# A three-block language-model kernel: bias rows on 128 partitions in the opening, two output banks in mlstm, earlier constants for the third block

**Profile.** The page is one execution under the profiler, slowest core; times in us unless marked ns, Lnnn a source line. Parts: engine busy times, 40 slices in busy tenths (PEclk is TensorE's granted clock), DMA queues, the critical chain, the costliest instruction groups (busy, mean ns, idle before and its releaser), DMA issues. The chain is left out here.

```text
span 3755.7 us, 56986 instructions
## 1 busy us (share of the span) xinstructions
PE 3377.5 (90%) x24046; PEld 2765.4 (74%) x24046; DVE 2021.5 (54%) x3289; ACT 1225.3 (33%) x2135; POOL 201.8 (5%) x171
## 2 busy tenths in 40 slices
PE   7786999987999999889899998987699699999998
PEld 6775888955888888657677776865578487878886
DVE  4665564555255344486646777355746445465342
ACT  4442232345324233213433222233422224333231
POOL 3212320010000000000000000000100020000000
PEclk9987998988999999995799999998899889999999
DMA  3443112200322322420022322312022002232221
GB/s 116 128 131 88 32 32 84 98 1 26 99 95 91 101 90 90 127 74 25 29 72 80 101 85 89 102 56 89 24 84 93 6 2 96 77 109 91 100 96 56
DMA packets 99397, 287.83 MB, mean 77 GB/s; under 512 B 19674, under 2 KB 23898, under 8 KB 97096
## 3 DMA queue, kind: packets, MB, share of 16 engines
q1 hardware_dynamic: 94064, 270.35, 22.4%
q10 hardware_dynamic: 5080, 13.83, 1.4%
HBM read 264.22 MB, written 19.89 MB: 76 GB/s over the span
## 5 line engine op out<-in xcount | busy, mean ns | idle before, releaser
L233 PE MATMUL acc<-h_hi,whi 128*128 128x512 f32 x1992 | 800.6, 402 | 73.2 <-DVE wlo L425 50.8
L233 PE MATMUL acc<-h_hi,wlo 128*128 128x512 f32 x1992 | 791.2, 397 | 0.0
L233 PE MATMUL acc<-h_lo,whi 128*128 128x512 f32 x1928 | 769.4, 399 | 0.0
L233 PEld LDWEIGHTS acc<-h_hi,whi 128*128 128x128 f32 x1992 | 378.9, 190 | 183.4 <-DVE wlo L425 52.9
L331 DVE TENSOR_TENSOR wlo<-wbuf,whi 128x1024 fp32r<-128x1024 f32 (+3 forms) x277 | 318.5, 1150 | 271.4 <-ACT whi L249 269.0
L233 PEld LDWEIGHTS acc<-h_hi,wlo 128*128 128x128 f32 x1992 | 379.0, 190 | 87.7
L233 PEld LDWEIGHTS acc<-h_lo,whi 128*128 128x128 f32 x1928 | 367.1, 190 | 86.4 <-issue 2.9
L249 ACT ACTIVATE whi<-wbuf 128x1024 fp32r<-128x1024 f32 (+3 forms) x277 | 274.6, 991 | 346.7 <-PE acc L233 322.8
L233 PE MATMUL acc<-arena_round,whi 128*128 128x512 f32 x736 | 236.3, 392 | 4.8 <-DVE arena_round L391 4.8
L331 DVE TENSOR_TENSOR wlo<-ahead,whi 128x1024 fp32r<-128x1024 f32 (+3 forms) x132 | 152.3, 1154 | 139.9 <-ACT whi L249 139.1
L249 ACT ACTIVATE whi<-ahead 128x1024 fp32r<-128x1024 f32 (+3 forms) x132 | 131.4, 995 | 173.6 <-PE acc L233 173.6
(11 more groups left out here) (744 smaller groups left out, 6282.1 us busy)
## 6 DMA issues: line engine op xcount, KB each, us to landing
wbuf<-in_mlp_out SPq DMA_DIRECT2D x46, 512.0 KB, 3.3
wbuf<-in_mlp_in SPq DMA_DIRECT2D x45, 512.0 KB, 3.3
wbuf<-in_w_gates SPq DMA_DIRECT2D x38, 512.0 KB, 3.3
wbuf<-in_ffn_up SPq DMA_DIRECT2D x29, 512.0 KB, 3.4
wbuf<-in_w_qkv SPq DMA_DIRECT2D x23, 512.0 KB, 3.4
rwkv_factors<-factors SPq DMA_DIRECT2D x8, 1320.0 KB, 4.9
ahead<-in_mlp_in SPq DMA_DIRECT2D x19, 512.0 KB
wbuf<-in_w_rwkv SPq DMA_DIRECT2D x18, 512.0 KB, 4.7
```

Of the source, the lines that this page charges most:

```text
L233: mm = nc.tensor.matmul(acc[t % NB][:, 0:T], wt[s % ring][:, k - a, :], xt, start=(kx == 0 and q == 0), stop=(kx == job.K - 1 and q == 2))
```

**Old kernel.**

- time, median of 3: 3765.92 us
- the profiled execution's own time: 3757.46 us
- its span: 3755.7 us
- TensorE busy: 3377.5 us (90%)
- VectorE busy: 2021.5 us (54%)
- ScalarE busy: 1225.3 us (33%)
- moved by DMA: 287.83 MB, 77 GB/s

**Reference program.**

```python
def rms_norm(x, w, eps=NORM_EPS):                 # opens the first block
    xf = x.astype(jnp.float32)
    y = xf * lax.rsqrt(jnp.mean(xf * xf, axis=-1, keepdims=True) + eps)
    return (y * w.astype(jnp.float32)).astype(x.dtype)
...
def head_bias(dist):                              # second block, 8 heads
    bb = rel_bias[t5_bucket(dist)].astype(jnp.float32)
    return bb.reshape(dist.shape + (g, hpg)).transpose(2, 3, 0, 1)
...
def mlstm_chunk(carry, xs):                       # third block, 4 heads of 128
    C, n, m = carry
    q, k, v, li, lf = xs
    causal = jnp.tril(jnp.ones((CHUNK, CHUNK), dtype=bool))
    b = jnp.cumsum(lf, axis=-1)
    D = jnp.where(causal, b[..., :, None] - b[..., None, :] + li[..., None, :], -jnp.inf)
    inter = b + m[..., None]
    m_t = jnp.maximum(inter, jnp.max(D, axis=-1))
    P = jnp.exp(D - m_t[..., None]) * jnp.einsum('bhtk,bhsk->bhts', q, k)
    w_inter = jnp.exp(inter - m_t)
    num = jnp.einsum('bhts,bhsv->bhtv', P, v) + w_inter[..., None] * jnp.einsum('bhtk,bhkv->bhtv', q, C)
    den = jnp.sum(P, axis=-1) + w_inter * jnp.einsum('bhtk,bhk->bht', q, n)
    h = num / jnp.maximum(jnp.abs(den), jnp.exp(-m_t))[..., None]
    ...
    return (C, n, m_new), h

def reference(...):
    x = first_block(x, ...)
    x = second_block(x, ...)
    return third_block(x, ...)
```

**Patch.** It has three parts. In `opening`, TensorE makes each of the eight bias rows on all 128 partitions, in two alternating buffers, ScalarE copies them to SBUF between its copies of the normalised input, and the opening stores them to DRAM itself; the broadcast stores in `rwkv_project` are gone. In `mlstm`, `ps_o` and `ps_d` have two banks each (`ps_v` shares the bank of `ps_e` to make room), and the division is cut into `floor` and `divide`, which VectorE issues inside the next head. The nine constants of the third block are loaded on ScalarE's queue during the second block's last chain, and the stage that loaded them is gone. Left out below are changed signatures and calls, and a few removed declarations.

```diff
--- before.py
+++ after.py
...
@@ -632,7 +631,6 @@
                     sp.dma_start(fac_scr[i], facs[i % 2][:]).then_inc(stored[i % 2], 16)
                     sp.dma_start(bonus_scr[:, i, :], bonuses[i % 2][:]).then_inc(stored[i % 2], 16)
                     sp.dma_start(gate_scr[:, i, :], gates[i % 2][:]).then_inc(stored[i % 2], 16)
-                    sp.dma_start(far[:, 16 * i:16 * i + 16, :], row[:].rearrange("h (a w) -> h a w", a=1).broadcast_to([8, 16, 640])).then_inc(far_out, 16)
                     if i + 2 < 8:
                         vectors(i + 2)
                 sp.dma_start(early[:, :, 0:RM], fac_scr[0, :, :, 0:RM]).then_inc(early_in, 16)
...
@@ -1907,21 +1904,22 @@
                 TT(self.a[:, i, :], self.a[:, i, :], self.rstd[:], ALU.mult).then_inc(self.norm_ready, 1)
 
 
-def opening(nc, a, c, both, x, h, row, near, first):
+def opening(nc, a, c, both, x, h, far, near, first):
 
 
     H = T1 // 2
-    W = row.shape[1]
+    W = far.shape[2]
     M = near.shape[1] * near.shape[2]
     names = CONSTANTS[0][2:3] + CONSTANTS[0][1:2] + CONSTANTS[1]
     with stage(nc) as s:
         w, sq, rstd = s.sb("norm_w", [P, 8]), s.sb("squares", [P, 8, T1]), s.sb("rstd", [P, T1])
         rb, rev, res = s.sb("rb", [33, 8]), s.sb("rev", [33, W]), s.sb("res", [33, M])
-        cmp_row = s.sb("cmp_row", [8, M])
-        acc, ps_r, ps_c = (s.ps(n, [P, 2, BANK]) for n in ("sum_squares", "ps_r", "ps_c"))
+        cmp_row, rows = s.sb("cmp_row", [8, M]), s.sb("rows", [P, 8, W])
+        acc, ps_c = (s.ps(n, [P, 2, BANK]) for n in ("sum_squares", "ps_c"))
+        ps_r = [s.ps("ps_r", [P, 2, BANK]) for _ in range(2)]
         x_in = [s.sem("x_in") for _ in range(8)]
-        ones_in, w_in, tables_in, first_in, const_in, filled, rows_ready, cmp_out, stored, squared, order, summed, mean_ready, root_ready = (
-            s.sem(n) for n in ("ones_in", "w_in", "tables_in", "first_in", "const_in", "filled", "rows_ready", "cmp_out", "stored",
+        ones_in, w_in, tables_in, first_in, const_in, filled, rows_ready, rows_out, cmp_ready, cmp_out, stored, squared, order, summed, mean_ready, root_ready = (
+            s.sem(n) for n in ("ones_in", "w_in", "tables_in", "first_in", "const_in", "filled", "rows_ready", "rows_out", "cmp_ready", "cmp_out", "stored",
                                "squared", "order", "summed", "mean_ready", "root_ready"))
         normed, hi_ready = s.sem("normed"), s.sem("hi_ready")
 
...
@@ -1941,22 +1939,31 @@
                 sp.wait_ge(cmp_out, 1)
                 sp.dma_start(near, cmp_row[:].rearrange("h (a c) -> h a c", a=16)).then_inc(stored, 16)
                 sp.wait_ge(first_in, 16)
+                for n in range(8):
+                    sp.wait_ge(rows_out, n + 1)
+                    sp.dma_start(far[n], rows[:, n, :]).then_inc(stored, 16)
                 sp.wait_ge(const_in, 16 * len(names))
-                sp.wait_ge(stored, 16)
+                sp.wait_ge(stored, 16 * 9)
 
             @block.tensor
             def _(pe):
                 pe.wait_ge(tables_in, 48)
                 pe.wait_ge(filled, 1)
-                for out, table, n in ((ps_r, rev, W), (ps_c, res, M)):
-                    for i in range(2):
-                        mm = nc.tensor.matmul(out[0:8, i, 0:n // 2], rb[:], table[:, i * n // 2:(i + 1) * n // 2], start=True, stop=True)
-                    mm.then_inc(rows_ready, 1)
+                for i in range(2):
+                    mm = nc.tensor.matmul(ps_c[0:8, i, 0:M // 2], rb[:], res[:, i * M // 2:(i + 1) * M // 2], start=True, stop=True)
+                mm.then_inc(cmp_ready, 1)
                 pe.wait_ge(ones_in, 16)
                 pe.wait_ge(order, 7)
                 for i in range(2):
                     mm = nc.tensor.matmul(acc[:, i, 0:H], c["ones"][:], sq[:, 0, i * H:(i + 1) * H], start=True, stop=True)
                 mm.then_inc(summed, 1)
+                for n in range(8):
+                    if n > 1:
+                        pe.wait_ge(rows_out, n - 1)
+                    for i in range(2):
+                        mm = nc.tensor.matmul(ps_r[n % 2][:, i, 0:W // 2], rb[:, n:n + 1].broadcast_to([33, P]), rev[:, i * W // 2:(i + 1) * W // 2],
+                                              start=True, stop=True)
+                    mm.then_inc(rows_ready, 1)
 
             @block.scalar
             def _(act):
...
@@ -1967,15 +1974,15 @@
                 for k in range(8):
                     act.wait_ge(x_in[k], 16)
                     copy(sq[:, k, :], x[:, k, :], ACT.Square).then_inc(squared, 1)
-                act.wait_ge(rows_ready, 1)
-                copy(row[:].rearrange("h (a w) -> h a w", a=2), ps_r[0:8, :, 0:W // 2], ACT.Copy)
-                act.wait_ge(rows_ready, 2)
+                act.wait_ge(cmp_ready, 1)
                 copy(cmp_row[:].rearrange("h (a w) -> h a w", a=2), ps_c[0:8, :, 0:M // 2], ACT.Copy).then_inc(cmp_out, 1)
                 act.wait_ge(mean_ready, 1)
                 copy(rstd[:], rstd[:], ACT.Sqrt).then_inc(root_ready, 1)
                 for k in range(8):
                     act.wait_ge(normed, k + 1)
                     copy(h[0][:, k, :], sq[:, k, :], ACT.Copy).then_inc(hi_ready, 1)
+                    act.wait_ge(rows_ready, k + 1)
+                    copy(rows[:, k, :].rearrange("p (a w) -> p a w", a=2), ps_r[k % 2][:, :, 0:W // 2], ACT.Copy).then_inc(rows_out, 1)
 
             @block.vector
             def _(dve):
...
@@ -2477,8 +2484,9 @@
         vt, mb, em = ([s.sb(n, [P, T2]) for _ in range(2)] for n in ("vt", "mb", "em"))
         ex, pt = ([s.sb(n, [P, T2]) for _ in range(2)] for n in ("ex", "pt"))
         den = s.sb("den", [P, T2])
-        ps_b, ps_e, ps_v, ps_o, ps_d = (s.ps(n, [P, BANK]) for n in ("ps_b", "ps_e", "ps_v", "ps_o", "ps_d"))
-        ps_k = [s.ps("ps_k", [P, BANK]) for _ in range(2)]
+        ps_b, ps_e = (s.ps(n, [P, BANK]) for n in ("ps_b", "ps_e"))
+        ps_v = ps_e
+        ps_k, ps_o, ps_d = ([s.ps(n, [P, BANK]) for _ in range(2)] for n in ("ps_k", "ps_o", "ps_d"))
         (col_ready, col_copied, b_ready, e_ready, v_ready, mb_ready, em_ready, v_copied, kq_ready, arg_ready, ex_ready, sig_ready, pt_ready, o_ready,
          done, order) = (s.sem(n) for n in (
              "col_ready", "col_copied", "b_ready", "e_ready", "v_ready", "mb_ready", "em_ready", "v_copied", "kq_ready", "arg_ready", "ex_ready",
...
@@ -2491,10 +2499,11 @@
                         pe.wait_ge(mb_ready, h)
                     nc.tensor.matmul(ps_b[:], c["head_sel"][:, h, :], rows[:, 1, :], start=True, stop=True).then_inc(b_ready, 1)
                     if h > 0:
-                        pe.wait_ge(em_ready, h)
+                        pe.wait_ge(v_copied, h)
                     nc.tensor.matmul(ps_e[:], c["head_sel"][:, h, :], rows[:, 2, :], start=True, stop=True).then_inc(e_ready, 1)
-                    if h > 0:
-                        pe.wait_ge(v_copied, h)
+
+                def values_by_token(h):
+                    pe.wait_ge(em_ready, h + 1)
                     for j in range(TN):
                         mm = nc.tensor.transpose(ps_v[:, j * P:(j + 1) * P], z[:, 8 + h, j * P:(j + 1) * P], c["ident"][:])
                     mm.then_inc(v_ready, 1)
...
@@ -2510,11 +2519,11 @@
                     g, n = TN * h + j, T2 - j * P
                     if j == 0:
                         pe.wait_ge(v_copied, h + 1)
-                        if h > 0:
-                            pe.wait_ge(done, h)
+                        if h > 1:
+                            pe.wait_ge(done, h - 1)
                     pe.wait_ge(pt_ready, g + 1)
-                    nc.tensor.matmul(ps_o[:, j * P:T2], vt[h % 2][:, j * P:(j + 1) * P], pt[g % 2][:, 0:n], start=(j == 0), stop=(j == TN - 1))
-                    nc.tensor.matmul(ps_d[:, j * P:T2], c["ones"][:], pt[g % 2][:, 0:n], start=(j == 0), stop=(j == TN - 1)).then_inc(o_ready, 1)
+                    nc.tensor.matmul(ps_o[h % 2][:, j * P:T2], vt[h % 2][:, j * P:(j + 1) * P], pt[g % 2][:, 0:n], start=(j == 0), stop=(j == TN - 1))
+                    nc.tensor.matmul(ps_d[h % 2][:, j * P:T2], c["ones"][:], pt[g % 2][:, 0:n], start=(j == 0), stop=(j == TN - 1)).then_inc(o_ready, 1)
 
                 for j in range(TN):
                     mm = nc.tensor.transpose(ps_b[:, 4 * j:4 * j + 4], rows[:, 0, j * P:(j + 1) * P], c["ident"][0:4, 0:4])
...
@@ -2522,6 +2531,7 @@
                 pe.wait_ge(col_copied, 1)
                 prelude(0)
                 scores(0, 0)
+                values_by_token(0)
                 scores(0, 1)
                 for h in range(4):
                     values(h, 0)
...
@@ -2532,6 +2542,7 @@
                         prelude(h + 1)
                     values(h, 2)
                     if h < 3:
+                        values_by_token(h + 1)
                         scores(h + 1, 0)
                     values(h, 3)
                     if h < 3:
...
@@ -2593,34 +2604,42 @@
```

(57 more changed lines are left out.)

**Effect.** The edit saved 1.5% of the run time.

The changed kernel takes 3709.33 us (median of 4, 3707.86 to 3713.41), the kernel before 3767.89 us in the same comparison (median of 4). The ratio is 0.9852, 95% interval 0.9836 to 0.9868: 58.6 us faster. The profiled executions, with spans of 3755.7 and 3706.9 us, lie 48.8 us apart.

A forecast was written before the change was run, and what follows sets the result against it. TensorE is busy for 90% of the span, but the change acts where it stands still, and VectorE bounds mlstm; mlstm -15, constants -7 and opening +5 sum to -17 us, so 3749 us, range 3739 to 3758.

The forecast's parts named there:

- The main cause, priced at zero: First block's projection: the eight broadcast stores leave it, and it didn't wait for them; no term in the sum.
- The opening: Opening: six of eight bias rows alternate with ScalarE's copies, TensorE speeds up late, next stage begins near 36: +5 us.
- The prediction's own other way out: Opening: TensorE runs all eight rows at the slow pace, with slow stores, +10 us; part of the 3769 us case.
- The constants: Hand-over to the third block: the loading stage goes, nine issues on ScalarE's queue should cost nothing; -7 us.
- mlstm: Third block's mlstm, bound by VectorE: with two banks the first weighting no longer stands behind the division; about -15 us.
- The two middle intervals: mlstm, the two intervals after the first hand-over: each falls by about 5.3 us, to some 12.5 us.
- The first hand-over: mlstm, from the first head to the next: should come 6.3 us earlier.
- the last head with the exposed division at its end: mlstm's last head takes over a division, mostly hidden by waits: 1.5 us given back; the last division stays exposed.
- the first step: First block's projection: the claim that it didn't wait for the eight broadcast stores, so their leaving got no term.

**Why the prediction was wrong.**

The prediction was 3749 us, range 3739 to 3758; the kernel took 3709.33 us, 40 us less. The sign was right, the size was a third of the measured one, and one step carries the miss.

**The main cause, priced at zero.** The prediction held that the eight broadcast stores leave the projection, "which didn't wait for them". They did hold it up, and taking them out of the projection is the main cause of the gain: the stage shrank from 282.35 to 236.02 us. With the stores alone taken out of the kernel before, the projection took 235.4 us and the kernel was 42.5 us faster (ratio 0.9887, 0.9853 to 0.9921). No engine waits for these stores before the stage's end, and so no wait inside the stage names them. But they slow the loads beside them. The weight slab that ScalarE has to split next reached it 14.4 to 17.0 us after a feature tile's first store, instead of 9.0 to 10.4. ScalarE stood 29.1 us for this slab in five waits (9.1 after), VectorE 50.5 us for what ScalarE then did late (8.7 after), and TensorE, which needs VectorE's last result of a tile before it starts the next, stood 36.4 us in all before the first product of a tile (8.3 after). At the stage's end TensorE stood another 24.5 us (18.5 after). Its mean granted clock in the stage rose from 0.89 to 0.96, and its busy time for the same 1488 matmuls fell from 209.7 to 199.3 us. The 28.1, 6.0 and 10.4 us make 44.5 of the 46.3. The clue lay in the trace before: ScalarE's waits for that slab, up to 7.6 us long, and issues of about 3.3 us shortly behind each store, in a queue where most others took 0.3 to 1.3 us.

**Why the stores were slow.** It was mostly their form, not their 320 KB. One profile of each form gives the time of the projection and how long after a tile's first store the slab reached ScalarE (median of five tiles):

| the eight stores | projection, us | slab, us |
|---|---|---|
| 8 source partitions, outermost count 8 (before) | 282.35 | 14.7 |
| the same, from ScalarE's queue | 274.4 | 14.4 |
| 128 source partitions, outermost count 8 | 257.5 | 11.8 |
| 128 source partitions, outermost count 16 | 246.8 | 10.9 |
| 128 source partitions, contiguous target | 241.4 | 10.6 |
| no stores | 235.4 | 9.7 |

The same code took 282.35 us in one kernel and 278.6 us in another, so the last two steps are hardly more than that difference, and the first two rows may be less than 8 us apart. The two large steps, the source's 24.8 us and the outermost count's 10.7 us, are clear of it. Why 8 source partitions are slow no run took apart. The Trainium skill (SBUF — State Buffer, Door 1: The DMA port swizzle) puts partitions 0 to 3 and 4 to 7 on one port each, at about 27 GB/s; by that page a source of 8 partitions reads at about 54 GB/s, an estimate of 6 us for a store. The 70 GB/s that all transfers together moved behind a store in the kernel before agrees roughly; no run here varied the ports alone.

**The opening, +5 us forecast, +7.8 us measured.** The mechanism was right: ScalarE's copies alternate with TensorE's rows. The size was off because TensorE was said to speed up late and never did: 24 passes of 320 columns, without a gap, took 13.16 us, 0.55 us each, when the rows of before showed 0.57. The last copy began at 35.26 us and not near 32. The prediction's own other way out, +10 us, was right in that all rows ran at the slow pace, and wrong in the slow stores that it added to them: the last store was issued at 36.0 us and the next stage began at 39.17.

**The constants, -7 us forecast, -6.8 us measured.** From the last running sum's start to the next chain's first issue 8.99 us became 2.16. Nine issues spread over a chain cost nothing that shows: the stretch that holds them took 2240.1 us in the kernel with only the two small parts, and 2236.0 to 2242.6 us in four kernels without them.

**mlstm, -15 us forecast, -11.4 us measured** (73.12 to 61.72 us; 58.9 us, so -14.2, in the run with only the two small parts). The two middle intervals fell from 17.8 and 17.4 to 11.6 and 11.9 us, better than forecast. The first hand-over gave 4.1 us (15.73 to 11.65) instead of 6.3; the last head with the exposed division at its end gave back 3.1 us (14.9 to 18.0) instead of 1.5, and the stage's first weighting came 1.3 us later into it, which the prediction left out. In the run with only the two small parts the first interval was 9.4 us, so that the hand-over gave the 6.3 us of the forecast, at a granted clock of 1.00 against 0.77 in the changed kernel; one profile of each doesn't show what set the clock. The kernel with both small parts and the old opening and projection was 17 us faster (ratio 0.9955), where the forecast for these two was 22.

The range failed with the first step alone: the other terms were -15, -7 and +5 in the forecast and -11.4, -6.8 and +7.8 measured, 7 us apart in all, and with the measured ones the sum would have been 3756 us, inside the range.

**What to carry to other kernels.**

A transfer that nobody waits for isn't free: look at what is issued and landing beside it, and at issues that take several times their usual length. Where the profile names nothing for a wait, list everything that the code has the instruction wait for, look up when each ended, and follow the last of them back; here the way led from TensorE over VectorE and ScalarE to a late load. In these runs a store that reads 128 partitions, into a target in one piece or with an outermost count of 16, was the cheapest form (241.4 and 246.8 us for the stage, against 282.35). A value that must be repeated is better repeated by an engine that has time (here 16 small matmuls and 8 copies, +7.8 us) than by a DMA that reads 8 partitions 16 times (46.9 us). Moving the badly formed store to another queue didn't cure it (274.4 us).

**What was unexpected of the hardware.**

- Eight stores of 320 KB each, 2.6 MB of the 287.83 MB that the kernel moves, cost 46.9 us in their narrow form and some 6 us in the wide, contiguous one.
- The same bytes and the same target, with its 16 rows named before its 8 heads, were 10.7 us cheaper over eight stores, 1.3 us for each.
- TensorE kept to the pace of its lower level, 1.2 GHz, through 13.16 us of gapless float32 passes with 33 rows: a pass of 320 columns every 0.53 us, 1.67 ns for a column. The float32 passes of 264 columns with `lora_w` came every 0.44 us, also 1.67 ns for a column, right after TensorE had stood still for 7.6 us, and every 0.22 us where it had been busy. The projection's first passes of 264 columns took 0.42 us, and 0.28 us from 47.45 us on, after TensorE had been busy without a gap from 42.71 us. The granted clock of the opening's passes and of these is given as 1.00, so there only the passes' own durations show the level.
